# Feed forward parts in the middle of a float32 network: the first two blocks multiplied with x before its norm is known

### What is the reference?

```python
for l in range(2):
    h = modulate(rms_norm(x, ffn1_norm[l]), sh1, sc1)      # norm 0 and 3: before a feed forward part
    x = x + 0.5 * g1 * swiglu(h, w_gate, w_up, w_down)
    h = modulate(rms_norm(x, mix_norm[l]), sh2, sc2)       # norm 1 and 4: before a mixer
    x = x + g2 * mixer(h)
    h = modulate(rms_norm(x, ffn2_norm[l]), sh3, sc3)      # norm 2 and 5: before a feed forward part
    x = x + 0.5 * g3 * swiglu(h, w_gate, w_up, w_down)
# rms_norm(x, g) = x / sqrt(mean(x*x per token) + eps) * g ; modulate(h, sh, sc) = h * (1 + sc) + sh
# swiglu(h) = (silu(h @ w_gate) * (h @ w_up)) @ w_down, with 2816 hidden channels
```

### What was edited?

For parts 1, 2 and 3, blocks 0 and 1 are multiplied with x gs, not with h:

- `raw_residual` (DVE) and `raw_halves` (ACT) replace residual, squares and partial sums at these places. As soon as chunk c of x is there, ACT writes raw_hi(c) = round(x gs) and the square of x; DVE writes raw_lo(c) = x gs - raw_hi(c). Two further columns of raw_hi and raw_lo hold the shift, so a product has 258 columns, and column 256 is W shift.
- `gate_up_raw` (PE) multiplies block 0 chunk by chunk, each chunk as soon as raw_lo(c) is there, with the sums of squares of all 8 chunks (64 tiny products, before 48) ahead of its last chunk; then block 1, with `rows` behind its first two chunks. Gate and up each have a bank of their own. `busy`, the clearing of the gate-up banks and the sums and rows ahead of the part go at these three places.
- `raw_product` (DVE) follows: two copies of one column (W shift), gate and up each times the token factor, silu on ACT with W shift as its bias, and one operation (up + W shift) x silu. Before it was one silu and one product.
- Blocks 2 to 21 use h as before. DVE makes it now behind block 0 (chunks 0 and 1) and behind block 1 and gu_lo(2) (chunks 2 to 7); ACT's part of it stands in `shifted_part`. `gate_up_by_chunk` is gate_up(2) with a wait for each chunk.
- Down product 7 of block 0 waits for the product of block 1, since up of block 1 lies in its bank.
- raw_hi and part of raw_lo lie over the mixer's weight ring and gate_b, the rest of raw_lo over the end of the hidden activations' area.
- The residual of norms 2, 3 and 5 no longer sums pairs of squares; that of norms 1, 4 and 6 is as it was.

```diff
+        def raw_lo(c):
+            return raw_lo_first[:, c, :] if c < KC - 2 else raw_lo_last[:, c - KC + 2, :]
+
+        def raw_banks(r, b):
+
+            if b:
+                return gu_bank[1], tb[1]
+            return gu_bank[0], yb[0] if RAW[r] % 3 == 0 else tb[0]
...
+            def raw_sums(kt):
+
+                to = ss_bank(kt)
+                pe.wait_ge(sq_done, KC * kt + KC)
+                clear_rows(to)
+                for c in range(KC):
                     last = token_columns(to, c, ones[:, 0:2], c == KC - 1)
                 last.then_inc(ss_ps, 1)
...
-                def gate_up_first(kt, blocks):
-                    for b in blocks:
-                        pe.wait_ge(gu_lo_done, base + b + 1)
-                    by_chunk(kt, block_targets(blocks), range(KC - LATE))
-                    for b in blocks:
-                        by_chunk(kt, block_targets((b,)), range(KC - LATE, KC))
+                def raw_part(r, b, h, c):
+
+                    return passes(raw_banks(r, b)[h][:, 0:S + 2], (gu_hi[:, b, h, c, :], gu_lo[:, b, h, c, :]),
+                                  (raw_hi[:, c, 0:S + 2], raw_lo(c)[:, 0:S + 2]), c == 0, c == KC - 1)
+
+                def gate_up_raw(r):
+                    pe.wait_ge(gu_lo_done, base + 1)
+                    for c in range(KC):
+                        pe.wait_ge(raw_lo_done, RAW_STEP * r + c + 2)
+                        if c == KC - 1:
+                            raw_sums(RAW[r])
+                        for h in range(2):
+                            last = raw_part(r, 0, h, c)
+                    last.then_inc(gu_ps, 1)
+                    pe.wait_ge(gu_lo_done, base + 2)
+                    for h in range(2):
+                        for c in range(KC):
+                            if h == 0 and c == 2:
+                                rows(RAW[r])
+                            last = raw_part(r, 1, h, c)
+                    last.then_inc(gu_ps, 1)
+
+                def gate_up_by_chunk(n, kt):
+                    b = n % 2
+                    pe.wait_ge(prod_done, base + n - 1)
+                    pe.wait_ge(gu_lo_done, base + n + 1)
+                    clear(gu_bank[b])
+                    for c in range(KC):
+                        pe.wait_ge(hT_lo_done, KC * kt + c + 1)
+                        for h in range(2):
+                            last = passes(gu_bank[b][:, S * h:S * (h + 1)], (gu_hi[:, b, h, c, :], gu_lo[:, b, h, c, :]),
+                                          (hT_hi[:, c, :], hT_lo[:, c, :]), False, h == 1 and c == KC - 1)
+                    last.then_inc(gu_ps, 1)
 
...
+                        if dc == KC - 1 and n == 0 and raw:
+                            pe.wait_ge(prod_done, base + 2)
...
-                elif f:
-                    gate_up_first(kt, range(2 if pair else 1))
+                elif raw:
+                    gate_up_raw(f - 1)
+                    pe.wait_ge(prod_done, base + 1)
...
-                    gate_up(2)
+                    if raw:
+                        gate_up_by_chunk(2, kt)
+                    else:
+                        gate_up(2)
...
                 pe.wait_ge(tile_out, TILES * (l + 1))
-                sums(3 * l + 2)
-                busy(1)
-                rows(3 * l + 2)
-                busy(1)
-                for bank_ in gu_bank:
-                    clear(bank_)
                 ffn(2 * l + 1, True)
                 if l < DEPTH - 1:
-                    sums_after_ffn(2 * l + 1)
-                    busy(1)
-                    rows(3 * l + 3)
-                    busy(1)
-                    for bank_ in gu_bank:
-                        clear(bank_)
+                    pe.wait_ge(prod_done, FB * (2 * l + 2))
...
+            def raw_halves(r):
+
+                kt = RAW[r]
+                act.wait_ge(mod_done, kt)
+                act.activation(raw_hi[:, :, S:S + 2], mods[:, KC:2 * KC].unsqueeze(2).to_broadcast([P, KC, 2]), ACT.Copy).then_inc(raw_hi_done, 1)
+                for c in range(KC):
+                    act.wait_ge(x_ready, KC * (kt - 1) + c + 1)
+                    act.activation(raw_hi[:, c, 0:S], x[:, c, :], ACT.Copy, scale=gs[:, c:c + 1]).then_inc(raw_hi_done, 1)
+                    act.activation(sq_x[:, c, :], x[:, c, :], ACT.Square).then_inc(sq_done, 1)
+
+            def shifted_part(kt, chunks):
+
+                for c in chunks:
+                    act.wait_ge(t_ready, KC * kt + c + 1)
+                    act.activation(hT_hi[:, c, :], hT[:, c, :], ACT.Identity, bias=mods[:, KC + c:KC + c + 1]).then_inc(hT_hi_done, 1)
...
-                table(ACT.Silu)
-                if f == NFFN - 1:
-                    silu(0)
-                split_dn(0)
-                split_dn(1)
+                raw = 0 < f < NFFN - 1
+                if raw:
+                    kt = RAW[f - 1]
+                    split_dn(0)
+                    root(kt)
+                    split_dn(1)
+                    table(ACT.Silu)
+                else:
+                    table(ACT.Silu)
+                    if f == NFFN - 1:
+                        silu(0)
+                    split_dn(0)
+                    split_dn(1)
                 for n in range(FB - 2):
-                    if n or f < NFFN - 1:
+                    if n >= 2 * raw and (n or f < NFFN - 1):
                         silu(n)
-                    split_gu(n + 2)
+                    if raw and n == 0:
+                        silu(0)
+                        shifted_part(kt, range(2))
+                        split_gu(2)
+                        silu(1)
+                        shifted_part(kt, range(2, KC))
+                    else:
+                        split_gu(n + 2)
...
+                def raw_product(b):
+
+                    gate_, up_ = raw_banks(f - 1, b)
+                    dve.wait_ge(gu_ps, base + b + 1)
+                    dve.tensor_copy(ss[:, b:b + 1], gate_[:, S:S + 1]).then_inc(gate_scaled, 1)
+                    step.did(dve.tensor_copy(ss[:, 2 + b:3 + b], up_[:, S:S + 1]))
+                    dve.tensor_tensor(sg[:, b, :], gate_[:, 0:S], rstdT[:, :], ALU.mult).then_inc(gate_scaled, 1)
+                    step.then(dve.tensor_tensor(prod[:, b, :], up_[:, 0:S], rstdT[:, :], ALU.mult))
+                    dve.wait_ge(silu_done, base + b + 1)
+                    dve.scalar_tensor_tensor(prod[:, b, :], prod[:, b, :], ss[:, 2 + b:3 + b], sg[:, b, :], ALU.add, ALU.mult).then_inc(prod_done, 1)
+
+                raw = 0 < f < NFFN - 1
                 if f == NFFN - 1:
                     hidden(0)
                 split_dn(0)
                 if f == 0:
                     hidden(0)
+                if raw:
+                    kt = RAW[f - 1]
+                    root(kt)
                 split_dn(1)
+                if raw:
+                    dve.wait_ge(norm_rows, kt)
+                    dve.tensor_copy(rstdT[:, :], rows_ps).then_inc(rows_copied, 1)
+                    dve.wait_ge(rows_copied, f)
+                    raw_product(0)
+                    halves(0)
+                    scaled(kt, 0, rstdT[:, :])
+                    scaled(kt, 1, rstdT[:, :])
+                    shifted_lo(kt, 0)
+                    shifted_lo(kt, 1)
+                    raw_product(1)
+                    halves(1)
                 for n in range(FB - 2):
-                    if not (pair and n == 1) and (n or 0 < f < NFFN - 1):
+                    if not (pair and n == 1) and (n or 0 < f < NFFN - 1) and not (raw and n < 2):
                         hidden(n)
-                    if pair and n == 0:
+                    if pair and n == 0 and not raw:
                         hidden(1)
                     split_gu(base + n + 2, n % 2)
+                    if raw and n == 0:
+                        for c in range(2, KC):
+                            scaled(kt, c, rstdT[:, :])
+                            if c > 2:
+                                shifted_lo(kt, c - 1)
+                        shifted_lo(kt, KC - 1)
...
-                    if k + 1 < NORMS and c in (2, 4):
+                    if k % 3 == 0 and c in (2, 4):
                         partial(k + 1, c // 2 - 1)
+
+            def raw_residual(r):
+
+                k = RAW[r] - 1
+                dve.wait_ge(raw_hi_done, RAW_STEP * r + 1)
+                shift = mods[:, KC:2 * KC].unsqueeze(2).to_broadcast([P, KC, 2])
+                for part_, to in ((slice(0, KC - 2), raw_lo_first), (slice(KC - 2, KC), raw_lo_last)):
+                    last = dve.tensor_tensor(to[:, :, S:S + 2], shift[:, part_, :], raw_hi[:, part_, S:S + 2].bitcast(F32), ALU.subtract)
+                last.then_inc(raw_lo_done, 1)
+
+                def lo(c):
+                    dve.wait_ge(raw_hi_done, RAW_STEP * r + c + 2)
+                    dve.scalar_tensor_tensor(raw_lo(c)[:, 0:S], x[:, c, :], gs[:, c:c + 1], raw_hi[:, c, 0:S].bitcast(F32), ALU.mult, ALU.subtract)\
```

(9 more changed lines are left out.)

62 lines of the change are left out of this document (38 added, 24 removed).

### What does the profiler show before the change?

How to read it: one execution, slowest core, us unless ns; L and a number is a source line. 1 busy time by engine, 2 the same in 40 slices (tenths; PEclk the granted TensorE clock), 3 DMA queues, 4 the chain that set the end, 5 groups by cost and what they waited for, 6 DMA issues and landing times.

```text
span 1255.9 us, 26953 instructions
## 1 busy us (share of the span) xinstructions
PE 1237.8 (99%) x11498; PEld 1207.8 (96%) x11498; DVE 1001.5 (80%) x1633; ACT 602.3 (48%) x863; POOL 88.9 (7%) x159
## 2 busy tenths in 40 slices
PE   9999999999999999999999999999999999999997
PEld 7999999999999999999999999999999988999997
DVE  4899998887888667999988888899975857766665
ACT  4544434576433646433336675333354476543333
POOL 0111110000111040111110000000001000000000
PEclk9999999999999999999999999999998999999999
DMA  9999998452888653999994435645542442555540
GB/s 366 395 403 372 387 358 320 146 157 77 324 326 331 235 203 125 353 373 357 350 371 168 154 116 179 221 156 200 203 153 86 160 142 87 201 201 201 188 181 35
DMA packets 66102, 293.93 MB, mean 234 GB/s; under 512 B 7744, under 2 KB 8896, under 8 KB 51904
## 3 DMA queue, kind: packets, MB, share of 16 engines
q1 hardware_dynamic: 47552, 225.10, 49.3%
q0 software_dynamic: 18432, 67.12, 13.4%
HBM read 291.14 MB, written 1.05 MB: 233 GB/s over the span
## 4 chain that ended last, share of the span: by engine, by line
PE 92%; DVE 4%; ACT 2%; DMA 1%; issue 1%; SPq 0%; DVEq 0%; ACTq 0%
PE gu_bank L657 17%; PE gu_bank L658 16%; PE gu_bank L659 16%; PE y_bank L657 7%; PE y_bank L658 7%; PE y_bank L659 7%; PE t_bank L657 3%; PE t_bank L658 3%; PE t_bank L659 3%; PE gu_bank L709 1%; PE gu_bank L710 1%; PE gu_bank L713 1%; DVE dn_lo L1852 1%; PE y_bank L683 1%; PE y_bank L1108 1%
## 5 line engine op out<-in xcount | busy, mean ns | idle before, releaser
L657 PE MATMUL gu_bank<-hT_hi,gu_hi 128*128 128x256 f32 x1668 | 461.1, 276 | 1.9 <-DVE gu_lo L1865 1.0
L658 PE MATMUL gu_bank<-hT_lo,gu_hi 128*128 128x256 f32 x1668 | 460.7, 276 | 0.0
L659 PE MATMUL gu_bank<-hT_hi,gu_lo 128*128 128x256 f32 x1668 | 460.7, 276 | 0.0
L657 PEld LDWEIGHTS gu_bank<-hT_hi,gu_hi 128*128 128x128 f32 x1668 | 313.1, 188 | 2.5 <-DVE gu_lo L1865 1.3
L658 PEld LDWEIGHTS gu_bank<-hT_lo,gu_hi 128*128 128x128 f32 x1668 | 313.1, 188 | 0.0
L659 PEld LDWEIGHTS gu_bank<-hT_hi,gu_lo 128*128 128x128 f32 x1668 | 313.0, 188 | 0.0
L1857 DVE TENSOR_TENSOR gu_lo<-raw_gu,gu_hi 128x2048 fp32r<-128x2048 f32 x103 | 236.3, 2294 | 37.2 <-ACT gu_hi L1367 34.9
L1367 ACT ACTIVATE gu_hi<-raw_gu 128x2048 fp32r<-128x2048 f32 x100 | 191.1, 1911 | 44.3 <-DMA raw_gu<-ffn_gu 44.3
L1384 ACT ACTIVATE sg<-gu_bank 128x256 f32<-128x256 f32 x88 | 33.8, 384 | 348.5 <-PE gu_bank L659 348.5
L657 PE MATMUL y_bank<-act_hi,dn_hi 128*128 128x256 f32 x660 | 183.1, 277 | 0.0
L658 PE MATMUL y_bank<-act_lo,dn_hi 128*128 128x256 f32 x660 | 182.4, 276 | 0.0
(11 more groups left out here) (505 smaller groups left out, 2130.6 us busy)
## 6 DMA issues: line engine op xcount, KB each, us to landing
raw_gu<-ffn_gu SPq DMA_DIRECT2D x110, 1024.0 KB, 6.5
stage<-ada POOLq DMA_DIRECT2D x128, 512.0 KB, 7.7
raw_dn<-ffn_dn SPq DMA_DIRECT2D x110, 512.0 KB, 3.8
ring<-mix_w SPq DMA_DIRECT2D x72, 512.0 KB, 3.8
stage<-ada SPq DMA_DIRECT2D x8, 512.0 KB, 14.8
pro<-ada SPq DMA_DIRECT2D x6, 512.0 KB, 14.0
x<-x_in SPq DMA_DIRECT2D x1, 1024.0 KB, 5.8
ring<-ada SPq DMA_DIRECT2D x2, 512.0 KB, 17.7
```

Of the source, the lines that this page charges most:

```text
L657: pe.matmul(to, a[0], b[0], start=start, stop=False)
L658: pe.matmul(to, a[0], b[1], start=False, stop=False)
L659: return pe.matmul(to, a[1], b[0], start=False, stop=stop)
```

### What were the times without the change?

| what | before |
|---|---|
| median of 3 runs | 1257.43 us |
| the profiled execution | 1257.82 us |
| its span, first to last instruction | 1255.9 us |
| TensorE (PE) matmul busy | 1237.8 us, 99% |
| DVE, ACT, POOL busy | 1001.5, 602.3, 88.9 us |
| mean granted TensorE clock | 0.996 |
| HBM read | 291.14 MB, 233 GB/s over the span |

### What did the forecast say?

PE looked like the bound, but DVE's and ACT's work until gate_up(3) was taken to use up the gain at the entries: +0.74, +1.0 and +0.74 us, plus 0.24 in part 2, total +2.7, median 1260.2 us; range 1255 to 1267.

### Did it help?

New time over old: 1.0063, so slower.

| what | before | after |
|---|---|---|
| median | 1256.81 us (11 runs, 1253.56 to 1260.27) | 1264.46 us (11 runs, 1259.04 to 1270.56) |
| ratio after / before, 95% interval | | 1.0063 [1.0048, 1.0079] |
| span of the profiled execution | 1255.9 us | 1262.5 us |
| mean granted TensorE clock in it | 0.996 | 0.993 |
| mean over all executions | 0.997 | 0.993 |

The account below looks back on a forecast made before the run.

Parts of the forecast that it names:

- the sum: Entries of parts 1 to 3: +0.74, +1.0 and +0.74 us, another +0.24 in part 2; total +2.7 us.
- The chain: DVE and ACT steps from the root to gu_lo(3) at each entry; PE starts gate_up(3) at 27.9 us, after 2.8 idle.
- Y: Zero point of each entry: the last product ahead, where the sums are cleared; 295.61 us in part 1 before.
- what it counted as hidden: At each entry, the load of block 3 and the table load behind dn_hi(1), claimed to cost no time.
- the spacing of products, 0.1133 us: PE's time per product, from 48 products in 5.44 us inside a part, used for the entries.
- 0.24 for the hidden part of block 2 in part 2: Behind gate_up(3) in part 2, DVE's dn_lo(2) and three columns make PE wait: 33.58 against 33.34, +0.24 us.
- The two columns: Raw products of 258 columns against 256: 0.9 ns more each, 0.09 us an entry, left inside the rounding.
- the clock: Rival: idle at the entries lowers PE's clock, 3.2 us per entry where it happens, 1263.4 to 1269.8 us; chance 0.18.
- 4.4 us of light work at each entry: Argument against the clock falling: sums, rows and unread products at each entry before had not lowered it.
- Hidden (1249.0): Rival: DVE or ACT gets through the entry chain 2.8 us sooner, all 8.4 us won, 1249.0 us; chance 0.14.
- the 8.4 us of PE time: PE's gain over three entries if nothing were waited for: 2.9 us at parts 1 and 3, 2.6 at part 2.
- Slow raw products: Rival: raw products start late or run slow; 258 columns costing 10% more gives +3.3, 1263.5 us; chance 0.07.

Follow-up runs that it names:

- the first experiment: The changed kernel with ACT rounding gate/up block 3 (gu_hi) ahead of chunks 2 to 7 of h: 1256.12 us.
- the third: The changed kernel with raw products of 256 columns, the shift left out of blocks 0 and 1: 1262.86 us.
- the sixth run: The changed kernel with the row product at the start of raw block 1 and block 1's down weights split ahead of the root: 1262.83 us.
- Three moves of order and one more: Changed kernel; gu_hi(3) before chunks 2-7, down split before root, rows at raw block 1's start; DVE scales chunks 2, 3 in its wait: 1254.68 us.

### Why was the prediction right and where it was wrong?

The number lies in the range because the range was drawn to 1267 to take in falls of the clock, not because the sum held: the sum was +2.7 us and the median moved by 7.7. By the prediction's own signs, one that would show it wrong came: the granted clock fell within a part.

**The chain held.** Its steps, in us after Y of part 1, with what the profile of after shows:

| step | predicted | measured |
|---|---|---|
| PE reaches chunk 7 | 4.76 | 5.03 |
| clear and sums | 1.3 | 1.4 |
| root starts | 6.20 | 6.54 |
| dn_lo(1) | 7.58 | 7.78 |
| product of block 0 | 10.38 | 10.64 |
| gu_hi(2) | 12.97 | 13.16 |
| product of block 1 | 15.33 | 15.56 |
| chunk 2 of h | 18.72 | 18.95 |
| gu_hi(3) / gu_lo(3) | 23.55 / 25.5 | 23.72 / 25.65 |
| DVE idle ahead of gu_lo(3) | 1.9 | 1.3 |
| PE's waits around down product 7 | 0.35 and 0.45 | none and 0.3 |
| gate_up(2) ends | 25.07 | 25.74 |
| gate_up(3) starts | 27.9, after 2.8 idle | 28.09, after 2.3 to 2.4 |

Every step of ACT and DVE from the root to gate_up(3) is 0.15 to 0.35 us late, and that comes from ahead of the root. Raw products directly at Y, idle ahead of gate_up(3) at all three entries released by gu_lo, and gu_lo(3) waiting for gu_hi(3): all as said. Two smaller signs missed: PE comes so late to down product 7 that it waits only once, 0.3 us ahead of down(1), and its idle ahead of gate_up(3) is a little under the 2.5 to 3 us named, since gate_up(2) ends 0.7 us late. That ACT's order costs the gain, gu_hi(3) behind the last chunk, is what the first experiment shows. And what it counted as hidden is hidden: gu_hi(3) waits for no load, and the silu of block 0 waits for DVE's scaled gate, not for its table.

**First step that failed: the spacing of products, 0.1133 us.** It was read inside a part and used at the entry. The entries run at 0.118, raw blocks at 0.120. The rows on record already had it: before, the 96 products from 300.05 to the clears at 311.44 take 11.39 us, 0.1186 each. Rows of PE in part 1 after, in gate_up(3):

```profile
323.47 0.28 PE L688 MATMUL gu_bank<-hT_hi,gu_lo 128*128 128x256 f32 x1
323.58 0.28 PE L686 MATMUL gu_bank<-hT_hi,gu_hi 128*128 128x256 f32 x1
323.70 0.28 PE L687 MATMUL gu_bank<-hT_lo,gu_hi 128*128 128x256 f32 x1
323.82 0.28 PE L688 MATMUL gu_bank<-hT_hi,gu_lo 128*128 128x256 f32 x1
```

0.35 us for three, 0.1177 each. Two terms were mis-sized by it. The root comes 0.3 us later. And "the first step from which old and new run the same code" does not take the same time: gate_up(3) takes 5.73 us in place of 5.44, +0.29 in each part, which the sum had at nothing because it ended where gate_up(3) starts. The sum +2.7 becomes: +0.93, +1.19 and +0.92 to gate_up(3), and 3 x 0.3 behind it, in all +3.9. The prediction's 0.24 for the hidden part of block 2 in part 2 did not come (0.03 at most, by the run with five fillers). The two columns, put at 0.09 us an entry, are 0.2.

**Second: the clock.** It had a chance of 0.18 as a rival, at 3.2 us a fall. It is a part of what came: the mean loss went up by 4.8 us, and it goes away when the waits are filled. How many falls in the entries that makes in an average execution is open: at 1.5 to 1.9 us each it would be nearly three, while the nine entries with empty waits of 2.0 to 2.4 us in three profiles (after, the third and the sixth run) have five. The step that failed is the argument against it, that "4.4 us of light work at each entry did not make it fall before": the run without `busy` shows that the products that nobody reads were why. The price was too high as well. A fall in an entry is 3.4 us at half clock, and costs 1.5 to 1.9 us; 3.2 was the price of a stretch twice as long in the mixer (and there it is right: that stretch takes 147.1 to 147.8 us in the profiles whose clock stays up in it and 151.1 with 6.8 us at half clock). It was right that idle of this size decides it. The rule cited from the Trainium skill, page "TensorE: Matmul & The Clock Gate", section "Part 1: The HAM clock gate", that an idle array falls back to 1.2 GHz, pointed the right way here, with three waits of 2.3 to 2.4 us and one fall behind them in the profile of after; the rows of a stretch from which the change removed a part did not.

**The rivals.** Hidden (1249.0) needed the chain 2.8 us shorter. Three moves of order and one more make it so, and then down(2) comes 4.2 us sooner in all (full-clock time 5.2 us less): the whole of the 8.4 us of PE time was never to be had, since at 0.118 to 0.120 a product the 192 products from the first raw one to the end of gate_up(2) take 1.1 us more in each entry, and gate_up(3) 0.2 to 0.3. Slow raw products was right in direction: 5.9% over the 113.3 ns, of which the columns are some 2 points.

### What carries over to other kernels?

Work taken off the front of an engine's entry is only worth as much as the next thing that it waits for; follow the two engines beside it, down their own lists, to the first step that is the same in both kernels, and one step beyond. When a change leaves PE idle, price the idle time twice, as time and as clock, and look for what kept the clock up before, since a filler that is removed is a cost that no row of before shows. Compare full-clock times to judge a chain, and medians to judge a kernel; one profile of a kernel near such an edge is one draw.
